# A two-layer gated-recurrence backbone on eight cores: layer 0 in an order planned with other step lengths and ranks

**Profile.** The page is one execution under the profiler, slowest core; times in us unless marked ns, Lnnn a source line. Parts: engine busy times, 40 slices in busy tenths (PEclk is TensorE's granted clock), DMA queues, the critical chain, the costliest instruction groups (busy, mean ns, idle before and its releaser), DMA issues.

```text
span 851.0 us, 14616 instructions; the slowest of 8 cores (843.8 to 851.0 us)
## 1 busy us (share of the span) xinstructions
PE 690.8 (81%) x4536; PEld 393.7 (46%) x4536; DVE 479.4 (56%) x801; ACT 521.5 (61%) x891; POOL 263.6 (31%) x307
## 2 busy tenths in 40 slices
PE   1039767868785889979989798999999999988794
PEld 0025443435443456445534445464655565543342
DVE  1235458458466786661246669435755665573397
ACT  3647948778875957644431446246766765665486
POOL 8001233424333435221125120132344234303164
PEclk9999978879897999876967788899999999997798
DMA  8999921631543150330335955861562754415234
GB/s 165 275 148 101 106 36 29 62 57 31 86 54 63 31 76 17 66 63 2 50 63 133 239 170 209 121 66 44 82 65 53 119 82 35 97 39 183 77 125 173
DMA packets 109722, 78.51 MB, mean 92 GB/s; under 512 B 50216, under 2 KB 102084, under 8 KB 109648
## 3 DMA queue, kind: packets, MB, share of 16 engines
q0 software_dynamic: 74048, 33.87, 34.0%
q1 hardware_dynamic: 35600, 43.72, 15.9%
HBM read 89.42 MB, written 22.02 MB: 131 GB/s over the span
## 4 chain that ended last, share of the span: by engine, by line
PE 59%; DVE 12%; ACT 10%; issue 10%; DMA 6%; POOL 1%; another core or an unknown queue 1%; DVEq 0%; ACTq 0%; SPq 0%; POOLq 0%
PE P L778 14%; DMA mem<-ada_w 5%; PE P L951 5%; PE S L778 3%; PE Y L778 2%; PE O L778 2%; PE O L916 2%; PE P L916 2%; PE X L778 1%; PE O L1042 1%; PE Y L1008 1%; DVE mem L1658 1%; PE P L794 1%; PE S L916 1%; DVE mem L1653 1%
## 5 line engine op out<-in xcount | busy, mean ns | idle before, releaser
L778 PE MATMUL P<-hT,mem 128*128 128x512 bf16 x744 | 177.2, 387 | 11.9 <-ACT mem L1291 6.9
L778 PEld LDWEIGHTS P<-hT,mem 128*128 128x128 bf16 x744 | 72.7, 100 | 97.4 <-issue 23.7
L1941 POOL TENSOR_TENSOR mem<-mem 128x512 bf16<-128x512 f32 x24 | 27.7, 1156 | 146.0 <-ACT mem L1330 146.0
L1909 POOL TENSOR_TENSOR ogT<-ogT,mem 128x512 bf16<-128x512 bf16 x24 | 31.1, 1295 | 75.7 <-ACT mem L1253 73.8
L1138 ACT ACTIVATE mem<-mem 128x1024 bf16<-128x1024 f32 x30 | 31.7, 1057 | 37.1 <-DVE mem L1643 26.1
L1550 DVE TENSOR_TENSOR_SCAN mem<-consts_sb,mem 128x516 f32<-128x516 f32 x36 | 50.2, 1395 | 3.7
L1851 POOL TENSOR_TENSOR xe<-mem,zero 128x8 f32<-128x8 f32 x36 | 11.1, 311 | 119.3 <-DVE mem L1550 107.7
L951 PE MATMUL P<-mem,hT 128*128 128x256 bf16 x384 | 45.4, 273 | 0.2 <-DVE mem L1687 0.2
L1684 DVE TENSOR_TENSOR mem<-P,mem 128x512 bf16<-128x512 f32 x32 | 21.9, 684 | 41.8 <-PE P L778 41.8
L1896 POOL TENSOR_TENSOR mem<-mem,ge 128x512 bf16<-128x512 f32 x24 | 25.3, 1054 | 58.7 <-DVE mem L1604 57.3
L778 PE MATMUL S<-hT,mem 128*128 128x512 bf16 x144 | 43.3, 458 | 0.0
(11 more groups left out here) (370 smaller groups left out, 1743.9 us busy)
## 6 DMA issues: line engine op xcount, KB each, us to landing
mem<-ada_w POOLq DMA_DIRECT2D x12, 1024.0 KB, 15.3
mem<-x SPq DMA_DIRECT2D x24, 512.0 KB, 11.9
y<-mem SPq DMA_DIRECT2D x15, 512.0 KB, 2.9
mem<-w_in_odd POOLq DMA_DIRECT2D x24, 256.0 KB, 7.1
mem<-w_in_even POOLq DMA_DIRECT2D x21, 256.0 KB, 9.7
st_r<-mem SPq DMA_DIRECT2D x16, 256.0 KB, 3.3
mem<-w_in_even POOLq DMA_DIRECT2D x6, 512.0 KB, 9.4
hT<-y SPq DMA_DIRECT2D x6, 512.0 KB, 9.0
```

Of the source, the lines that this page charges most:

```text
L778: mm = eng.matmul(bank[:, :], lhsT=W[:, kc, c0:c0 + 128], rhs=hT[:, kc, tok0:tok0 + 512], start=kc == 0, stop=kc == 7)
L1909: eng.tensor_tensor(out=og, in0=og, in1=rr[Ra.index(e) % 2], op=ALU.mult).then_inc(*g_r.up(e))
L1941: eng.tensor_tensor(out=rs1, in0=r1, in1=sg1[:, p * 512:(p + 1) * 512], op=ALU.mult).then_inc(*g_w.up((h, p)))
```

**Old kernel.**

| | us |
|---|---|
| median of 3 runs | 852.47 (851.17 to 853.81) |
| the profiled execution | 852.97 |
| its span on the slowest core (core 2) | 851.0 |
| spans of the 8 cores | 843.8 to 851.0 |
| PE busy / DVE / ACT / POOL on core 2 | 690.8 / 479.4 / 521.5 / 263.6 |

**Reference program.**

```python
def chunk_gated_linear(q, k, v, log_g, s0):
    # S_t = diag(g_t) S_{t-1} + k_t v_t^T, o_t = S_t^T q_t, chunkwise
    bcum = jnp.cumsum(gc, axis=2)
    ...
    o = (o_intra + o_inter).reshape(b_, t, h, v.shape[-1])
    return o, s_final

def even_mixer(h, s0_a, s0_b, lb, w_in, gk_w, gk_b, gn_w, w_out):
    p = h @ w_in
    aq, ai, af_f, af_b, ag, bq, bk, bv, bg, bl_f, bl_b = jnp.split(p, EVEN_SPLIT_IDX, axis=-1)
    ...
    o_a, st_a = bidir_scan(hd(jax.nn.silu(aq), H_A), (-jnp.expm1(lf_f), -jnp.expm1(lf_b)), hd(ai, H_A), (lf_f, lf_b), s0_a)
    o_b, st_b = bidir_scan(hd(bq, H_B) * (DK_B ** -0.5), (kb, kb), hd(bv, H_B), (...), s0_b)
    o = jnp.concatenate([o_a, o_b], axis=2)
    o = group_rms_norm(o, gn_w).astype(h.dtype) * jax.nn.silu(jnp.concatenate([ag, bg], axis=-1))
    return o @ w_out, st_a, st_b

x = x + gate * mixer(rms_norm(x) * (1 + scale) + shift)     # every layer
```

**Modification.** Only `plan0()` and its constants change. The lengths assumed for the steps are set anew (a projection 1.9 to 1.76, S on PE 0.8 to 1.12, T 0.35 to 0.26, K 0.45 to 0.26, O 1.0 to 0.72 and so on). The single bonus for R is replaced by a table of one number for each kind of step on each engine. Four dependencies of the planner's model change: the fetch of the bias row G now follows the states K(4,1,0) and K(4,0,1) on POOL and no longer the end of y and z alone; the loads D of the residual follow stores and m(0,5); N follows all of head 5's T, K and S. No instruction is added or dropped: each engine has the same steps, 337 on PE, 307 on ACT, 282 on DVE, 130 on POOL, in another order. Changes of ACT's table between the steps of layer 0 are 41 in the order before and 31 in the new one.

```diff
-            add("PE", u, {"y": 0.4, "z": 0.4}.get(k, 1.9), *(deps + early(before)))
-            add("ACT", u, {"a": 1.4, "b": 1.4, "l": 0.3, "y": 0.7, "z": 0.7}.get(k, 0.6), at("PE", u), *before)
+            add("PE", u, {"y": 0.3, "z": 0.3}.get(k, 1.76), *(deps + early(before)))
+            add("ACT", u, {"a": 1.45, "b": 1.45, "l": 0.3, "y": 0.7, "z": 0.7}.get(k, 0.6), at("PE", u), *before)
...
-    add("-", ("G",), 3.0, *[at("PE", (w, 5, q)) for w in "yz" for q in QORD])
+    add("-", ("G",), 3.0, at("POOL", ("K", 4, 1, 0)), at("POOL", ("K", 4, 0, 1)), *[at("PE", (w, 5, q)) for w in "yz" for q in QORD])
...
-                add("PE", ("S",) + e + (s,), 0.8, at("DVE", ("M",) + e), old)
+                add("PE", ("S",) + e + (s,), 1.12, at("DVE", ("M",) + e), old)
...
-            score = (round(t, 2), SWITCH * turn - way[k] - (SOONER if k[1][0] == "R" else 0.0))
+            score = (round(t, 2), SWITCH * turn - way[k] - EARLIER.get(k[0], {}).get(k[1][0], 0))
...
-SOONER = 40.0
+
+EARLIER = {
+    "PE": {"q": -11, "a": 170, "l": -9, "y": -1, "z": -2, "R": 374, "n": -9, "J": -6, "H": -176},
...
+}
```

More of the change, by code:

```diff
@@ L193, in plan0 @@
             old = [at("PE", ("O", p - 1, q, s)) for s in subs(p - 1)] if p else []
-            add("DVE", ("M",) + e, 1.45, at("ACT", ("X",) + e), after("DVE", "M"), *(own + old))
+            add("DVE", ("M",) + e, 1.58, at("ACT", ("X",) + e), after("DVE", "M"), *(own + old))
             take("kt", 3, ("DVE", ("M",) + e), ("PE", ("T",) + e), *[("PE", ("S",) + e + (s,)) for s in ss])
             order.append(e)
-            add("PE", ("T",) + e, 0.35, at("DVE", ("M",) + e), after("PE", "T"), (("PE", ("K",) + order[-4]), -1.0) if len(order) > 3 else None)
+            add("PE", ("T",) + e, 0.26, at("DVE", ("M",) + e), after("PE", "T"), (("PE", ("K",) + order[-4]), -1.0) if len(order) > 3 else None)
             take("bank", 8, ("PE", ("T",) + e), ("ACT", ("T",) + e))
@@ L207, in plan0 @@
             gain = ("ACT", ("A", p, 2)) if q == 2 else ("POOL", ("B", p, 0))
-            add("PE", ("K",) + e, 0.45, at("ACT", ("T",) + e), after("PE", "K"), (gain, -0.5), *vs)
+            add("PE", ("K",) + e, 0.26 if p < 4 else 0.45, at("ACT", ("T",) + e), after("PE", "K"), (gain, -0.5), *vs)
             take("bank", 8, ("PE", ("K",) + e), ("DVE", ("K",) + e))
@@ L211, in plan0 @@
             old = [at("POOL", ("K", p - 1, q_, d), 6.0) for q_ in ([2] if q == 2 else [0, 1])] if p else []
[L212 removed]
+            add("DVE", ("K",) + e, 1.2 if q == 2 else 1.72, at("PE", ("K",) + e), after("DVE", "K"), (gain, LAG), *old)
             old = [at("PE", ("O", p - 1, q, s)) for s in subs(p - 1)] if p else []
[L214 removed]
+            add("POOL", ("K",) + e, 1.3 if q == 2 else 2.5 if ends else 1.1, at("DVE", ("K",) + e), after("POOL", "K"), *old)
         for q in (2, 0):
             qs = [2] if q == 2 else [0, 1]
[L217 removed]
+            add("POOL", ("A", p, q), 1.2, *([at("POOL", ("E", p, q_, d)) for q_ in qs for d in range(2)] + ([at("ACT", ("A", p - 1, q))] if p else [])))
             add("ACT", ("A", p, q), 0.25, at("POOL", ("A", p, q)), *[at("POOL", ("K", p - 1, q_, d)) for q_ in qs for d in range(2) if p])
@@ L231, in plan0 @@
                 take("bank", 8, ("PE", ("R",) + e), ("ACT", ("R",) + e))
-                add("ACT", ("R",) + e, 1.35, at("PE", ("R",) + e), late)
+                add("ACT", ("R",) + e, 1.42, at("PE", ("R",) + e), late)
                 take("rr", 2, ("ACT", ("R",) + e), ("POOL", ("R",) + e))
-                add("POOL", ("R",) + e, 1.2, at("ACT", ("R",) + e), at("DVE", ("O",) + e))
+                add("POOL", ("R",) + e, 1.3, at("ACT", ("R",) + e), at("DVE", ("O",) + e))
     done5 = at("DVE", ("M", 5) + QD[-1])
@@ L240, in plan0 @@
         for hf in range(2):
[L241 removed]
+            add("PE", ("n", c, hf), 0.5, at("DVE", ("m", 0, 5)), at("PE", ("n", 0, hf)) if c else None)
             add("ACT", ("n", c, hf), 0.6, at("PE", ("n", c, hf)), *[at("PE", u) for u in units0(4) if u[0] in "qkg"])
@@ L259, in plan0 @@
             k, us = ("H", q, kc), [at("PE", u) for u in units0(5) if u[0] not in "yz"]
-            add("PE", k, 0.45, *[at("DVE", ("N", 4 * q + j)) for j in range(4)])
+            add("PE", k, 0.26, *[at("DVE", ("N", 4 * q + j)) for j in range(4)])
             add("ACT" if kc % 2 == 0 else "DVE", k, 0.8, at("PE", k), at("DVE", ("m", 1, 3), 1.0), *us)
```

19 lines of the change are left out of this document (10 added, 9 removed), and 3 rows, old and new, of the table EARLIER.

**Estimate beforehand.** No engine fills layer 0; ACT is fullest in its first half, PE busiest in the second with a lowered clock. Terms 15.5 - 3 + 11 + 5.7 + 3.5 - 6 gave 27 us, 852.5 to 825.5; range 802 to 846.

**Outcome.** Faster: a run takes 4.4% less time than it did.

The changed kernel takes 814.99 us in the median of four runs, the kernel before 852.11 in the runs beside it. One of the four (832.21 us) was slow on two cores at a lower clock; it counts in this median, but every ratio and comparison here leaves such runs out. The ratio is 0.9556 (95% interval 0.9533 to 0.9580). The forecast was 825.5, inside a range of 802 to 846. The direction came out, and the waits that were named went; the gain is 37.1 us where 27 had been forecast. The profiled execution took 813.43 us, with a span of 811.1. The cores are as even as before: the longest core of each die and the dies' medians, from the view of the cores, are

A forecast was written before the change was run, and what follows sets the result against it.

The forecast's parts named there:

- Head 0, 15.5 less 3: Layer 0 up to T(1,2,0): 15.5 us gained as K(0,2,1)'s bank wait goes and ACT idles less, 3 off for hand-overs.
- Heads 1 to 3, 11: T(1,2,0) to T(3,0,1): fewer table changes and ACT steps shrink the stretch by 17 us, a third taken back; gain 11.
- I take back a third: Heads 1 to 3: the 17 us gain cut to 11, because PE and DVE become more alike to ACT in load.
- waits halve, up to 31: Heads 1 to 3, upper bound: waits also halve as fewer steps depend on what is just ahead; 17 + 14 = 31 us.
- The table load's price: ACT in layer 0: a load takes 1.283 us, a whole change 1.30; ten fewer are 12.8 us, following the trace.
- Bias row, 5.7: Head 4 to 5: bias row fetched ahead of m(0,5)'s large load, so PE's 5.7 us wait goes; bounds 0 and 9.
- end, 3.5: End of layer 0: H(2,0)'s 5.0 us wait for N goes, four later H cost 1.5; gain 3.5, bounds -2 and 5.
- rest, -6: Rest of layer 0's second half: denser small steps lower PE's clock, a 6 us loss; between +6 and -15.
- The waits move one for one: Rival: the ACT chain sets the pace, fewer loads lengthen waits; gain 10 to 15 us, 837 to 846; 0.22 with the clock rival.
- R holds PE: Rival: six R make PE wait 6 us each for the square on ACT; 9 us slower, 862; chance of slower 0.09.
- The clock: Rival: many short waits keep PE at 1.2 GHz as long as now; gain 15 us, 837; 0.22 with the moving waits.
- Fuller gain: Rival: heads 1 to 3 go like head 0, ACT 92% busy, clock stays up; gain 40 to 55, 798 to 812; chance 0.15.

The follow-up runs named there:

- the early R run: Changed kernel with R(0,1,0) and the square of O(0,0,0) moved earlier on ACT; ratio 0.9527 to the kernel before.
- early g: Kernel before with only g(0,1,0) moved early, its tanh on ACT and its product on DVE; ratio 0.9947 to the kernel before.
- those that free banks: Changed kernel with new ranks kept only for g, v, b on ACT and g, O on DVE, R at 40 elsewhere; 0.9866 of the kernel before, 841 us.
- the dependencies alone: Kernel before with only the planner's four new dependencies, old step lengths and old bonus for R; ratio 0.9983 to the kernel before.
- ranks on PE: Changed kernel with the new ranks on PE only, R at 40 on ACT and POOL, none on DVE; ratio 1.0029 to the kernel before.

**Why the prediction was right, and where its sum was too small.**

**What bounds the kernel.** The reading that no engine fills layer 0 and that ACT is the fullest in the first half holds. Two runs bear on it: 13.6 us more of work on ACT made heads 1 to 3 8.8 us longer, and with PE's longest wait taken apart they took as long as before (the early R run). ACT's work alone does not set the length, though: without the small ranks it idles 40 to 51 us.

**Head 0, 15.5 less 3.** Right: 12.9 us. T(1,2,0) is on PE at 147.9, in the forecast 145 to 150, T(0,0,0) at 110.7 for 110.5, K(0,2,1) has no wait. The cause holds in part: the bank of g(0,1,0) alone is worth 4.5 us (early g), and ACT's idle time fell by 14.4 us. What else of the new order gives the other 8 us or so is not shown; the hand-followed sum had taken the place as one.

**Heads 1 to 3, 11.** This is the term that was mis-sized: 11 us forecast, 21.3 measured. Its first step was sound. ACT's work was to fall by 17 and fell by 15.4. The step that failed is "I take back a third", the 6 us by which ACT's idle time was to grow; it shrank by 5.8. The bound named beside it (waits halve, up to 31) was on the right side. Behind this lies a reason told too simply. Fewer loads alone do nothing: with 13 or 14 loads and without the ranks three orders take 139.5 to 155.4 us, against 140.6 before. With the ranks the loads do count in this stretch: ten more made it 8.8 us longer, of which the time as a whole shows 4.4. So the gain here is the two together, with the ranks as the condition. Why the ranks keep ACT fed, and which of them does it, stays open; the two subsets tried alone (those on PE, those that free banks) do not, and leaving out the three for banks on ACT costs some 4 us.

**The table load's price.** The loads take 1.283 us again, and one of them fills 1.32 us from the end of the step before (156.79) to the step behind it (158.11). The Trainium skill, ScalarE: Activation LUTs, What ACT_TABLE_LOAD costs, counts about 2.66 us with the drain; the trace does not agree here either. Ten inserted loads with five small tanh made ACT 13.6 us busier and its idle time in that stretch 4.8 us shorter, so no further cost hides in the gaps; ten at 2.66 us would be an estimated 26.6.

**Bias row, 5.7, end, 3.5, rest, -6: together 3.2.** Measured 6.3, inside the bounds given, but less right in its parts. The bias row behaved as told: it is fetched at 328.2, the load follows at 336.1, and DVE waits 0.46 us, for PE.

```profile
335.72 0.68 DVE L1535 TENSOR_TENSOR mem<-P,mem 6x512 f32<-6x512 f32 x1 [0.46 <-PE P L742]
```

But that the 5.7 us are a gain of the time is not shown: the dependencies alone removed the wait and gained nothing measurable. At the end the 5.0 of H(2,0) went as forecast, and the tail cost more than the 1.5 said: from the end of the last J to the end of the last H it was 11.2 us (522.8 to 534.0), it is 15.4 (478.2 to 493.7). PE waits there for the last blocks of x, through DVE:

```profile
475.90 1.23 DVE L1651 TENSOR_TENSOR mem<-mem 128x1024 f32<-128x1024 f32 x1 [3.05 <-DMA mem<-x]
```

```profile
481.44 0.38 PE L755 MATMUL Y<-identb,mem 128*128 128x128 bf16 x4 [1.88 <-DVE mem L1642]
482.70 0.53 PE L755 MATMUL P<-identb,mem 128*128 128x128 bf16 x4 [0.87 <-DVE mem L1642]
```

So the end gave about 1 us (5.0 less 4.2) and not 3.5, and the part "rest" was not the loss of 6 it was put at, as the three together are 6.3 us. That their sum is only 3.1 us off is partly luck: the end was put too high and the rest too low.

**The rivals.** *The waits move one for one* is what happened to each part by itself (dependencies, early g, ranks on PE) and not to the whole. What spoke for it, a wait of R(0,0,0) of some 6 us for its square, was there: the square came 6.6 us late. Its bank came 3.8 us later still, which the prediction did not see, so R waits 10.4, and it costs nothing. *R holds PE* did not come: one R waits 6 us or more, not six. R can hold PE, though: in the run with the new lengths and the old bonus four R wait 34 us and the kernel is slower. The forecast had blamed the large rank of R on PE and the square on ACT; it came without that rank, and three of the four waited for a bank that DVE's gating product frees. *The clock:* the mean of layer 0 is 0.85 in both, no worse. The fall was in the second half as said; the mean in 267 to 333 is 0.74, with PE busy for 61.6 of 66 us, where the first window behind T(3,0,1) had 0.89 before:

```profile
267.00:333.00 66.00, 61.57 (x426) 37.38 (x427) 45.93 (x82) 38.53 (x65) 27.05 (x40) 0.74 0.23 42
333.00:494.00 161.00, 152.29 (x873) 77.28 (x872) 93.13 (x137) 76.86 (x144) 37.55 (x44) 0.82 0.59 121
```

*Fuller gain* had 798 to 812 and ACT 92% busy: it is 89% in head 0 and 81% in heads 1 to 3, in between, and the time of 815 is just above its range.

**From the sum to the time.** Forecast 26.7, measured 40.4 in layer 0, 39.5 between the two profiled executions and 37.1 between the medians; the profiled execution of the changed kernel is its fastest run. T(3,0,1) at 267 is 3 us ahead of the 270 to 282 named, the end of layer 0 at 494 is 13 ahead of 507.

**What to carry to other kernels.**

In a loop in which three engines are loaded alike, the length of one engine's wait is a poor price for it: the 11.4 us wait was worth 4.5, the 10.4 us one nothing, the 5.7 us one nothing by itself. Set the sum up from the work and the idle time of the engine that paces the stretch, here ACT, and ask of the order whether it keeps that engine fed; here work saved on it (table loads) shortened the stretch only then. Better lengths in a list scheduler are not safe by themselves: here they lost 14 us with the old bonus and gained 9 with the new ranks (824 to 815), so time the two together.
